# Projections and scaling of the recurrent layer made one stage

## The diff under test

`phase_scale` is gone and its work is done inside `phase_project`. The order of the large projections becomes keys, queries, values (`MIX_ORDER`, and the order in which the weight slabs are loaded). VectorE makes the decays' sums after the third mix and ahead of the fourth; ScalarE takes their exponentials. The key norm is made for each tile on 128 partitions: square, one matmul with `bones`, root, clamp and reciprocal. VectorE does all key products (GpSimd does none), and takes the queries from PSUM with the decay multiplied in. The 8 norm matmuls stand between key and query projections, the 8 bonus matmuls between those of the values. The ring of PSUM banks for projections goes from 8 to 6. What follows is unchanged.

```diff
--- before.py
+++ after.py
@@ -143,17 +143,23 @@
 
 
 R_XT, R_MIX, R_R, R_K, R_V, R_A, R_S, R_BON = 0, 1, 3, 4, 5, 6, 7, 8
-MIX_ORDER = [3, 4, 5, 0, 1, 2]
+MIX_ORDER = [3, 4, 5, 1, 0, 2]
 
 
 def phase_project(k):
 
     nc, io = k.nc, k.io
     mixbase, mixed = k.sem("mixbase"), k.sem("mixed")
-    one_minus = k.sem("one_minus_mu")
+    vec_made = k.sem("vec_made")
     vec_in, lora_in_in, lora_out_in, const_in = (k.sem(n) for n in ("vec_in", "lora_in_in", "lora_out_in", "const_in"))
     xt_in = [k.sem(f"xt_in{i}") for i in range(2)]
     tile_full, tile_free = k.sem("proj_full"), k.sem("proj_free")
+    dec_sum, dec_diff, dec_inv, dec, kept, dec_prev = (
+        k.sem(n) for n in ("dec_sum", "dec_diff", "dec_inv", "dec", "decay_kept", "dec_prev"))
+    squared, summed, rooted, clamped, inverted = (
+        k.sem("norm_" + n) for n in ("squared", "summed", "rooted", "clamped", "inverted"))
+    blend, newkey, head_key, beta, spent = (k.sem("key_" + n) for n in ("blend", "new", "head", "beta", "spent"))
+    r_scaled, dots, dots_full, bonus = k.sem("r_scaled"), k.sem("dots"), k.sem("dots_full"), k.sem("bonus")
     base = k.slabs
     k.slabs += 6
     xT = k.act(R_XT)
@@ -164,9 +170,18 @@
     lhid = k.small[0:64, 48:560]
     sgate = k.small[:, 560:1072]
     k.sgate = sgate
-    out = {3: R_R, 4: R_K, 5: R_V}
+    omka = k.small[:, 1072:1080]
+    k.chunk_decay = k.small[:, 1108:1172].rearrange("p (k c) -> p k c", k=KT)
+    Rr, Kk, Vv, Aa, Ss, Bon = (k.act(i) for i in (R_R, R_K, R_V, R_A, R_S, R_BON))
+    spare = lambda j, i: k.slots[j][:, 8 * T + i * T:8 * T + (i + 1) * T]
+    hk, nk = ([spare(j, i) for j in range(2)] for i in range(2))
 
     first = [0, 9, 18, 19, 27, 35]
+    K0, R0, V0 = 19, 27, 35
+    RING = 6
+
+    def bank(n):
+        return k.bank[n % RING]
 
     with nc.Block() as block:
         @block.sync
@@ -178,19 +193,17 @@
                              ).then_inc(xt_in[i], 16)
             sp.dma_start(k.region(8, 0, 2048), io["lora_in"]).then_inc(lora_in_in, 16)
             sp.dma_start(k.region(8, 2048, 2048)[0:64, :], io["lora_out"]).then_inc(lora_out_in, 16)
+            sp.dma_start(k.const[:, :], io["const"]).then_inc(const_in, 16)
             for n in range(6):
-                if n == 2:
-                    sp.dma_start(k.const[:, :], io["const"]).then_inc(const_in, 16)
                 if n >= 2:
-                    sp.wait_ge(tile_full, 19 + 4 * (n - 1))
-                load_slab(k, sp, n % 2, io["w_rkv"][n])
-            sp.wait_ge(const_in, 16)
+                    sp.wait_ge(tile_full, K0 + 4 * (n - 1))
+                load_slab(k, sp, n % 2, io["w_rkv"][(2, 3, 0, 1, 4, 5)[n]])
 
         @block.scalar
         def _(act):
             def mix_base(m):
                 if m == 0:
-                    act.wait_ge(one_minus, 1)
+                    act.wait_ge(vec_made, 1)
                 if m >= 2:
                     act.wait_ge(tile_full, first[m - 1])
                 for f in range(KT):
@@ -202,30 +215,57 @@
 
             def evacuate(n, dst, func, bias=0.0):
                 act.wait_ge(tile_full, n + 1)
-                act.activation(dst, k.bank[n % 8][0:dst.shape[0], :], func, bias=bias).then_inc(tile_free, 1)
+                act.activation(dst, bank(n)[0:dst.shape[0], :], func, bias=bias).then_inc(tile_free, 1)
+
+            def decay(f):
+                act.wait_ge(dec_sum, f + 1)
+                act.activation(Vv[:, f, :], Rr[:, f, :], ACT.Exp, scale=EM05).then_inc(dec_inv, 1)
+                act.wait_ge(dec_diff, f + 1)
+                act.activation(Ss[:, f, :], Ss[:, f, :], ACT.Exp, scale=-EM05).then_inc(dec_prev, 1)
+                act.wait_ge(dec_inv, f + 1)
+                act.activation(Rr[:, f, :], Rr[:, f, :], ACT.Exp, scale=-EM05).then_inc(dec, 1)
+                act.wait_ge(dec, f + 1)
+                act.activation(k.chunk_decay[:, f, :], Rr[:, f, CH - 1:T:CH], ACT.Copy).then_inc(kept, 1)
+
+            def square(f):
+                act.wait_ge(tile_free, K0 + f + 1)
+                act.activation(Bon[:, f, :], Kk[:, f, :], ACT.Square, scale=k.v("k_k", f)).then_inc(squared, 1)
+
+            def root(f):
+                act.wait_ge(summed, f + 1)
+                if f >= 2:
+                    act.wait_ge(spent, 3 * (f - 2) + 3)
+                act.activation(hk[f % 2], k.bank[6 + f % 2], ACT.Sqrt).then_inc(rooted, 1)
 
             mix_base(0)
             mix_base(1)
             evacuate(0, lhid, ACT.Tanh)
             for f in range(KT):
-                evacuate(1 + f, k.act(R_S)[:, f, :], ACT.Sigmoid, k.v("w0", f))
+                evacuate(1 + f, Ss[:, f, :], ACT.Sigmoid, k.v("w0", f))
             mix_base(2)
             evacuate(9, lhid, ACT.Identity)
             for f in range(KT):
-                evacuate(10 + f, k.act(R_A)[:, f, :], ACT.Sigmoid, k.v("a0", f))
+                evacuate(10 + f, Aa[:, f, :], ACT.Sigmoid, k.v("a0", f))
             mix_base(3)
             evacuate(18, sgate, ACT.Sigmoid)
-            for m in range(3, 6):
-                if m < 5:
-                    mix_base(m + 1)
-                for f in range(KT):
-                    evacuate(first[m] + f, k.act(out[m])[:, f, :], ACT.Identity)
+            mix_base(4)
+            for f in range(KT):
+                decay(f)
+            for f in range(KT):
+                evacuate(K0 + f, Kk[:, f, :], ACT.Identity)
+                square(f)
+                if f >= 4:
+                    root(f - 4)
+            mix_base(5)
+            for f in range(4, KT):
+                root(f)
+            for f in range(KT):
+                act.wait_ge(spent, 3 * f + 3)
+                evacuate(V0 + f, Vv[:, f, :], ACT.Identity)
 
         @block.vector
         def _(dve):
-            dve.wait_ge(vec_in, 16)
-            dve.tensor_scalar(omu, k.vec[:, 0:6, :], -1.0, 1.0, ALU.mult, ALU.add).then_inc(one_minus, 1)
-            for m in range(6):
+            def mix_shift(m):
                 for f in range(KT):
                     i = MIX_ORDER[m]
                     dve.wait_ge(mixbase, m * KT + f + 1)
@@ -233,6 +273,74 @@
                     dve.scalar_tensor_tensor(out=dst, in0=xT[:, f, 0:T - 1], scalar=k.v(f"mu{i}", f), in1=dst,
                                              op0=ALU.mult, op1=ALU.add).then_inc(mixed, 1)
 
+            def decay(f):
+                dve.wait_ge(tile_free, 1 + f + 1)
+                dve.tensor_tensor_scan(Rr[:, f, :], k.c("reset"), Ss[:, f, :], 0.0, ALU.mult, ALU.add).then_inc(dec_sum, 1)
+                dve.wait_ge(dec_sum, f + 1)
+                dve.tensor_tensor(Ss[:, f, :], Rr[:, f, :], Ss[:, f, :], ALU.subtract).then_inc(dec_diff, 1)
+
+            def key(f):
+                h, n = hk[f % 2], nk[f % 2]
+                dve.wait_ge(tile_free, 10 + f + 1)
+                dve.tensor_scalar(n, Aa[:, f, :], k.v("k_a", f), omka[:, f:f + 1], ALU.mult, ALU.add).then_inc(blend, 1)
+                dve.wait_ge(rooted, f + 1)
+                dve.tensor_scalar(h, h, 1e-12, None, ALU.max).then_inc(clamped, 1)
+                dve.wait_ge(blend, f + 1)
+                dve.wait_ge(tile_free, K0 + f + 1)
+                dve.tensor_tensor(n, n, Kk[:, f, :], ALU.mult).then_inc(newkey, 1)
+                dve.wait_ge(clamped, f + 1)
+                dve.reciprocal(h, h).then_inc(inverted, 1)
+                dve.wait_ge(inverted, f + 1)
+                dve.scalar_tensor_tensor(out=h, in0=Kk[:, f, :], scalar=k.v("k_k", f), in1=h, op0=ALU.mult,
+                                         op1=ALU.mult).then_inc(head_key, 1)
+                dve.wait_ge(newkey, f + 1)
+                dve.wait_ge(head_key, f + 1)
+                dve.wait_ge(dec_inv, f + 1)
+                dve.wait_ge(squared, f + 1)
+                dve.tensor_tensor(Kk[:, f, :], n, Vv[:, f, :], ALU.mult).then_inc(spent, 1)
+                dve.tensor_tensor(Aa[:, f, :], h, Aa[:, f, :], ALU.mult).then_inc(beta, 1)
+                dve.wait_ge(dec_prev, f + 1)
+                dve.tensor_tensor(Ss[:, f, :], h, Ss[:, f, :], ALU.mult).then_inc(spent, 1)
+                dve.wait_ge(beta, f + 1)
+                dve.tensor_tensor(Aa[:, f, :], Aa[:, f, :], Vv[:, f, :], ALU.mult).then_inc(spent, 1)
+
+            def query(f):
+                dve.wait_ge(tile_full, R0 + f + 1)
+                dve.wait_ge(kept, f + 1)
+                dve.tensor_tensor(Rr[:, f, :], bank(R0 + f), Rr[:, f, :], ALU.mult).then_inc(r_scaled, 1)
+                dve.wait_ge(r_scaled, f + 1)
+                dve.wait_ge(spent, 3 * f + 1)
+                dve.wait_ge(summed, f + 1)
+                dve.scalar_tensor_tensor(out=Bon[:, f, :], in0=Rr[:, f, :], scalar=k.v("r_k", f), in1=Kk[:, f, :],
+                                         op0=ALU.mult, op1=ALU.mult).then_inc(dots, 1)
+
+            def value(f):
+                dve.wait_ge(dots_full, f + 1)
+                dve.wait_ge(tile_free, V0 - KT + f + 1)
```

(141 more changed lines are left out.)

## The program it belongs to

```python
def rwkv7_time_mix(x, mu, w_rkv, w0, w1, w2, a0, a1, a2, g1, g2, k_k, k_a, r_k, gn_g, gn_b, w_o):
    B, T, D = x.shape                       # 1, 512, 1024
    H, N = RWKV_HEADS, RWKV_HEAD            # 16 heads of 64
    xx = token_shift(x) - x
    mix = lambda i: x + xx * mu[i]
    rkv = jnp.einsum('mbtd,mde->mbte', jnp.stack([mix(0), mix(1), mix(2)]), w_rkv)
    w = -jax.nn.softplus(-(w0 + jnp.tanh(mix(3) @ w1) @ w2)) - 0.5
    a = jax.nn.sigmoid(a0 + (mix(4) @ a1) @ a2)
    g = jax.nn.sigmoid(mix(5) @ g1) @ g2
    heads = lambda z: z.reshape(B, T, H, N).astype(jnp.float32)
    r, k, v, w, a = heads(rkv[0]), heads(rkv[1]), heads(rkv[2]), heads(w), heads(a)
    kk = k * k_k.reshape(H, N).astype(jnp.float32)
    kk = kk / jnp.maximum(jnp.sqrt(jnp.sum(kk * kk, -1, keepdims=True)), 1e-12)
    k = k * (1.0 + (a - 1.0) * k_a.reshape(H, N).astype(jnp.float32))
    decay = jnp.exp(-jnp.exp(w))
    ...
    bonus = jnp.sum(r * k * r_k.reshape(H, N).astype(jnp.float32), -1, keepdims=True) * v
```

## Baseline

| | before |
|---|---|
| time, median of 3 runs | 2734.26 us (2729.88 to 2734.72) |
| the profiled execution: its time / its span | 2733.46 us / 2731.8 us |
| PE busy (share of the span) | 2415.3 us (88%) |
| DVE busy | 1491.8 us (55%) |
| ACT busy | 1150.8 us (42%) |
| POOL busy | 274.1 us (10%) |
| mean granted clock of TensorE | 0.937 of full speed |

### Its profile

The page is one execution under the profiler, slowest core; times in us unless marked ns, Lnnn a source line. Parts: engine busy times, 40 slices in busy tenths (PEclk is TensorE's granted clock), DMA queues, the critical chain, the costliest instruction groups (busy, mean ns, idle before and its releaser), DMA issues. The chain is left out here.

```text
span 2731.8 us, 39113 instructions
## 1 busy us (share of the span) xinstructions
PE 2415.3 (88%) x13225; PEld 1822.1 (67%) x13225; DVE 1491.8 (55%) x2343; ACT 1150.8 (42%) x1717; POOL 274.1 (10%) x280
## 2 busy tenths in 40 slices
PE   8995499999997999978999788849999999999928
PEld 3441299999536888864456454548888889889813
DVE  3004755555434444223013774359899989989942
ACT  6103222322202444111100565048888888888810
POOL 0002623434000000000000000110000000000020
PEclk9996699999989999989999899869999999999969
DMA  3210000000202222231223000069999999999831
GB/s 143 70 53 0 0 1 0 0 0 0 116 0 71 98 97 95 94 137 54 76 80 123 32 1 1 31 257 358 342 354 365 345 354 368 344 354 367 309 146 62
DMA packets 97884, 389.20 MB, mean 142 GB/s; under 512 B 11488, under 2 KB 12000, under 8 KB 93664
## 3 DMA queue, kind: packets, MB, share of 16 engines
q1 hardware_dynamic: 91904, 367.95, 36.7%
q0 software_dynamic: 5920, 20.46, 2.0%
HBM read 374.20 MB, written 12.07 MB: 141 GB/s over the span
## 5 line engine op out<-in xcount | busy, mean ns | idle before, releaser
L2011 DVE TENSOR_TENSOR moe_lo<-moe_raw,moe_hi 128x1024 fp32r<-128x1024 f32 x506 | 605.5, 1222 | 85.8 <-ACT moe_hi L1965 84.0
L1965 ACT ACTIVATE moe_hi<-moe_raw 128x1024 fp32r<-128x1024 f32 x506 | 532.6, 1059 | 126.4 <-PE bank L1956 64.5
L1938 PE MATMUL bank<-moe_hi,moe_gh 128*128 128x256 f32 x1320 | 376.3, 285 | 23.9 <-DVE moe_h L2020 16.1
L1939 PE MATMUL bank<-moe_lo,moe_gh 128*128 128x256 f32 x1320 | 371.8, 282 | 0.0
L1940 PE MATMUL bank<-moe_hi,moe_gl 128*128 128x256 f32 x1320 | 371.5, 281 | 0.0
L1938 PEld LDWEIGHTS bank<-moe_hi,moe_gh 128*128 128x128 f32 x1320 | 249.6, 189 | 30.7 <-DVE moe_h L2020 21.9
L1939 PEld LDWEIGHTS bank<-moe_lo,moe_gh 128*128 128x128 f32 x1320 | 249.7, 189 | 0.6
L1940 PEld LDWEIGHTS bank<-moe_hi,moe_gl 128*128 128x128 f32 x1320 | 249.8, 189 | 0.0
L1000 DVE TENSOR_TENSOR ffn_lo<-ffn_raw,ffn_hi 128x1024 fp32r<-128x1024 f32 x66 | 80.9, 1226 | 205.5 <-ACT ffn_hi L971 205.5
L461 PE MATMUL bank<-slot_a 128*128 128x128 f32 (+1 forms) x1216 | 161.7, 278 | 0.0
L971 ACT ACTIVATE ffn_hi<-ffn_raw 128x1024 fp32r<-128x1024 f32 x66 | 70.0, 1061 | 192.6 <-PE bank L947 103.6
(11 more groups left out here) (331 smaller groups left out, 4175.7 us busy)
## 6 DMA issues: line engine op xcount, KB each, us to landing
moe_raw<-in_m_up SPq DMA_DIRECT2D x341, 512.0 KB, 5.9
moe_raw<-in_m_down SPq DMA_DIRECT2D x165, 512.0 KB, 6.3
ffn_raw<-in_w_up SPq DMA_DIRECT2D x44, 512.0 KB, 3.5
slot_a<-in_w_rkv SPq DMA_DIRECT2D x6, 2048.0 KB, 8.2
ffn_raw<-in_w_down SPq DMA_DIRECT2D x22, 512.0 KB, 3.5
rows_y<-moe_y POOLq DMA_DIRECT2D x15, 512.0 KB, 6.7
slot_b<-in_w_kv SPq DMA_DIRECT2D x6, 1024.0 KB, 4.9
slot_a<-in_w_o_a SPq DMA_DIRECT2D x2, 2048.0 KB, 10.8
```

The source lines that it names most:

```text
L1938: pe.matmul(out, gh[:, cols], wh[:, w], start=first, stop=False)
L1939: pe.matmul(out, gh[:, cols], wl[:, w], start=False, stop=False)
L1965: act.activation(hi[u % RING][:, :], raw[u % RING][:, :], ACT.Copy).then_inc(s["hi"], 1)
L2011: dve.tensor_tensor(lo[u % RING][:, :], raw[u % RING][:, :], f32(hi[u % RING][:, :]), ALU.subtract).then_inc(s["lo"], 1)
```

## Forecast, written ahead of the run

TensorE was taken to bound the projections, a four-engine chain the scaling behind them. Overlapped, 215.8 + 1 + 14 and a 1.3 us tail end the stage near 232 us, not 318.3: 2648 us, 2647 with the clock gain (2638 to 2662).

## Timing with the edit

The edit saved 3.3% of the run time.

The changed kernel takes 2644.74 us (median of 4 runs, 2644.26 to 2647.74) against 2734.31 us before (4 runs, 2729.88 to 2734.72): ratio 0.9674, 95% interval 0.9662 to 0.9685. In the profiled executions the span went from 2731.8 to 2642.6 us, 89.2 us less.

The account below looks back on a forecast made before the run.

Parts of the forecast that it names:

- TensorE sets the end of the merged stage: Projections with scaling beside them: TensorE, busy for all of a 30 us window at full clock, bounds them.
- The new matmuls cost TensorE 14 us: Merged stage: 16 matmuls with the block of ones, two records each at about 0.43 us, together 14 us.
- The decays ahead of the fourth mix start it 5 us late and cost TensorE about 1 us: VectorE before the fourth mix: 15 us of scans and subtractions, 9.4 us idle there; TensorE loses about 1 us.
- A key tile costs VectorE about 8.8 us, and the keys just fit: Key tiles from near 89 us: query of tile 3 taken at about 171 us, wanted by the ring near 175.
- the last query that matters: The query of tile 3, forecast to be taken from PSUM at about 171 us; the ring wants it near 175.
- A reciprocal on 128 partitions costs what it cost on 16: Key tiles on VectorE: a reciprocal of 3.34 us, as measured on 16 partitions.
- the open risk: Key tiles: reciprocal time grows with partitions to 27 us, a tile takes 32 us, total about 2826 us.
- The recurrence finds the clock up and gives one more microsecond: Recurrence behind the stage: finding TensorE's clock up gives perhaps one us more, 2647 us in place of 2648.
- Sum: Whole kernel: stage end at about 232 us in place of 318.3; 2647 us forecast, between 2638 and 2662.
- the forecast 86: Merged stage: its end at about 232 us in place of 318.3 us, 86 us less.

## Looking back

### Why the prediction was right, and where a term was off

The main cause of the measured 89.6 us: the scaling work left the path. Before, it stood alone between the last projection and the recurrence and ended at 318.3 us. Now it runs beside TensorE's projections, and the stage ends at 231.4 us, 86.9 us earlier. The same new work put back behind the projections, as a block of its own, ended its stage at 323.15 us and took 2740.28 us, 1.0014 (1.0004 to 1.0023) of the kernel before. So none of the gain is from cheaper work. What the old operations would have given beside the projections was not measured.

The prediction went step by step:

- **TensorE sets the end of the merged stage.** Right. From the first large projection to the end of the stage the changed kernel took 180.25 us, and 180.26 when it was run again. With the 16 new matmuls issued twice, 32 more records, it was 194.00 us, 13.75 us more, all that they cost. With one and with two more VectorE products per key tile it was 180.26 and 180.25 us.
- **The new matmuls cost TensorE 14 us.** Right: 0.43 us a record, and 13.75 us for the 32 that were added.
- **The decays ahead of the fourth mix start it 5 us late and cost TensorE about 1 us.** Right. The mix came at 50.29 us against 45.29. From the gate's first matmul to the first large projection TensorE took 7.70 us against 6.97, 0.7 us more. The low-rank stages hid the rest.
- **A key tile costs VectorE about 8.8 us, and the keys just fit.** The mechanism was right, the size was off: a key tile took 8.0 us from start to start (97.52 to 105.55 us). The forecast added up whole operations, but one product began 0.60 us behind the other while each took 0.69. The 0.8 us less, eight times over, are 6 of the 8 us by which the last query that matters came early, at 163.2 us and not 171. The other two are in the adding up: the forecast's own terms (a start at 89 us, eight tiles of 8.8, a mix of 5.4) and three queries of 1.4 as measured give 169. The margin was 12.7 us, not 4. It was measured by filling it: with two more products in each tile that query came 11.9 us later, and TensorE did not wait. With the reciprocal of each tile taken three times, 53.5 us more, the query came at 217.7 us, TensorE waited, and the stage ended at 276.2 us (2691.88 us in all).
- **A reciprocal on 128 partitions costs what it cost on 16.** This was the open risk, with 2826 us if it failed. It took 3.35 us against 3.34. The Trainium skill, "VectorE: DVE Perf Modes", in "First, the fixed hardware budget", describes a lane as one of 128 partitions and says that the reciprocal is an iterative divide with a repeat count of 8. By that the number of partitions would not enter, and the trace agrees (3.35 and 3.34 us).
- **The recurrence finds the clock up and gives one more microsecond.** This step failed. The recurrence took 393.0 us in both kernels, from its first to its last matmul. The clock was still full when it began (231.9 us), but TensorE sat idle for 6.8 us ahead of its first matmul, and the granted clock fell to the lower level at 234.0 us. So the first 3.9 us of its matmuls ran at 1.2 GHz, against 3.35 us of them before.
- **Sum.** 2647 us forecast, 2644.74 measured, and 2650.76 when the same kernel was timed again beside others. The stage is within 1 us of the forecast 86; it alone gives 2734.3 - 86.9 = 2647.4 us. In the profiled pair a further 3.4 us came from attention and routing, whose code is unchanged (356.1 us against 359.5), and 0.9 us went back later. The length of that stretch goes with the clock near its start and not with the change: 356.1 to 356.5 us in three traces with a granted clock of 0.87 and 0.91 in its first 38.7 and next 40 us, 359.4 to 359.7 in three with 0.82 and 0.83, the kernel before and the one with two more products among them, 357.4 in the one with the new matmuls twice (0.82 and 0.87), and 362.7 in the one with one more product (0.82 and 0.79). What decides the clock there was not found, and the 3.4 us can't be claimed for the change. That the time came out 2.3 us under the forecast is owed to that stretch, which the forecast had left alone: luck, as far as these runs tell.

### What to carry to other kernels

A stage between two barriers in which no engine is full can be worth its whole length once its work is put beside a stage that is bound by one engine. Before that is built, two sums decide: what the work adds to the bound engine's queue (here 16 matmuls, 14 us, paid in full), and when the helping engine hands back the last buffer that the bound engine wants (here 12.7 us early). The total of busy time on the helping engine is not the test; the time of that one release is.

### What the runs showed of the hardware

Products of two operands on VectorE took 0.68 or 0.69 us throughout in the new kernel, where GpSimd does nothing in the stage. In the old loop, beside GpSimd's products, one of them took 1.55 us and another 1.75 us on average for the same 128x512. The profile of before groups them so:

```profile
L367 DVE TENSOR_TENSOR slot_a<-slot_a,arena_a 128x512 f32<-128x512 f32 x8 | 12.4, 1549 | 1.2 <-DVE slot_a L364 0.2
...
L381 DVE TENSOR_TENSOR arena_a<-slot_a 128x512 f32 x8 | 14.0, 1750 | 0.0
```

That is (1.55 - 0.69 + 1.75 - 0.69) x 8 = 15.4 us in eight tiles. The Trainium skill, "SBUF — State Buffer", in "SBUF: two separate sides", says that a VectorE instruction with two SBUF inputs and a GpSimd instruction that reads SBUF share a port pair: whichever starts first holds it for its whole instruction, and the other waits. The rows agree:

```profile
259.22 1.63 POOL L405 TENSOR_TENSOR arena_a<-slot_a 128x512 f32 x1
259.64 1.75 DVE L381 TENSOR_TENSOR arena_a<-slot_a 128x512 f32 x1
```

VectorE's product began inside GpSimd's and ended at 261.39 us, 0.54 us after GpSimd's end at 260.85. This is no part of the gain: the new work, which uses no GpSimd and gives its 32 products to VectorE, was as long as the old when it stood alone.

Waits of 4.6 to 6.5 us on TensorE cost more than themselves: in the kernel with the reciprocal of each key tile taken three times, single projection groups behind them took 8.0 to 9.9 us in place of 7.03, at a mean granted clock of 0.88 to 0.71, between the levels of 1.2 and 2.4 GHz. Behind a wait of 2.51 us it was a group of 8.73 us, at 0.81.
